# Group A of the mixer: the eight-tile projection portion of a query tile ahead of both heads' transposes instead of half a portion ahead of each

### What is the reference?

```python
def even_prompt(h, w_in, table, w_out):
    ...
    qa, ka, va, qb, kb, vb = [t.reshape(B, T, -1, HEAD_DIM) for t in split_cols(h @ w_in, EVEN_SPLITS)]
    q_pos, k_pos = band_positions(T, A_PAST_CHUNKS)
    oa = softmax_attend(qa.reshape(B, nc, CHUNK, A_HEADS, 1, HEAD_DIM),
                        band_gather(ka, A_PAST_CHUNKS), band_gather(va, A_PAST_CHUNKS),
                        rel_bias(table, q_pos, k_pos), band_mask(q_pos, k_pos, A_PAST_CHUNKS),
                        HEAD_DIM ** -0.5)
    ...
    ob = blocked_queries(lambda qblk, qp: stick_breaking(qblk, kb, vb, qp, pos), qb)
    y = jnp.concatenate([oa.reshape(B, T, -1), ob.reshape(B, T, -1)], axis=-1) @ w_out
```

### What was edited?

The eight input tiles of a query tile's portion are multiplied in one call ahead of the loop over the two heads. The transposes of the two heads then follow one another with no matmuls of the projection between them. The group D branch, which shares the loop, is as it was.

```diff
                 self.pe_scores(e, j, t + 1, (0, 1))
             if t:
                 self.pe_out(e, j, t - 1, more)
+            if self.kind == "A":
+                self.stream.products(e, j + 1, KT * t, KT * t + KT)
             for h in range(2):
-                if self.kind == "A":
-                    self.stream.products(e, j + 1, KT * t + 4 * h, KT * t + 4 * h + 4)
-                else:
+                if self.kind == "D":
                     self.project(e, j, 2 * t + h, more, 0)
                     self.project(e, j, 2 * t + h, more, 1)
                 self.pe_turn(e, j, 2 * t + h)
```

### Where does the old version spend its time?

One profiled execution on the slowest core, in us unless ns is written; L12 is line 12 of the kernel. 1 busy time (PEld: TensorE's weight loads), 2 busy tenths in 40 slices (PEclk: granted clock), 3 DMA queues, 4 the chain that ended last, 5 costly groups with the idle time before them and its releaser, 6 DMA issues. The chain is left out here.

```text
span 3140.5 us, 48800 instructions
## 1 busy us (share of the span) xinstructions
PE 2947.1 (94%) x17408; PEld 2581.3 (82%) x17408; DVE 1759.3 (56%) x3207; ACT 871.3 (28%) x2000; POOL 694.5 (22%) x396
## 2 busy tenths in 40 slices
PE   6999999998999999999989899888989999999997
PEld 4878777755999999999988755554579999999997
DVE  4444466653755556555555255666376555555556
ACT  3444444422211111111131144455241111111113
POOL 2111111101333223222331100000043232233323
PEclk8999999999999999999999999999999999999999
DMA  2111111001111111111011100000011111111111
GB/s 96 42 50 56 52 39 38 28 24 51 42 48 42 48 42 48 42 48 42 21 53 41 40 9 8 7 11 27 24 61 43 44 44 48 41 42 48 42 41 57
DMA packets 52847, 127.65 MB, mean 41 GB/s; under 512 B 11808, under 2 KB 20016, under 8 KB 52688
## 3 DMA queue, kind: packets, MB, share of 16 engines
q1 hardware_dynamic: 44208, 108.33, 10.7%
q0 software_dynamic: 5312, 16.80, 1.5%
q10 hardware_dynamic: 3168, 0.18, 0.1%
HBM read 111.52 MB, written 13.76 MB: 40 GB/s over the span
## 5 line engine op out<-in xcount | busy, mean ns | idle before, releaser
L1518 PE MATMUL ps<-hh,wh 128*128 128x384 f32 (+1 forms) x2096 | 689.9, 329 | 15.3 <-DVE hl L183 9.1
L1518 PE MATMUL ps<-hl,wh 128*128 128x384 f32 (+1 forms) x2096 | 688.8, 329 | 0.0
L1518 PE MATMUL ps<-hh,wl 128*128 128x384 f32 (+1 forms) x2096 | 688.2, 328 | 0.0
L1688 POOL TENSOR_TENSOR wl<-raw,wh 128x1024 fp32r<-128x1024 f32 x132 | 382.0, 2894 | 1014.3 <-ACT wh L1620 1014.3
L1518 PEld LDWEIGHTS ps<-hh,wh 128*128 128x128 f32 x2096 | 395.2, 189 | 19.7 <-DVE hl L183 10.9
L1518 PEld LDWEIGHTS ps<-hh,wl 128*128 128x128 f32 x2096 | 395.6, 189 | 0.0
L1518 PEld LDWEIGHTS ps<-hl,wh 128*128 128x128 f32 x2096 | 394.0, 188 | 0.4
L1620 ACT ACTIVATE wh<-raw 128x1024 fp32r<-128x1024 f32 x132 | 138.6, 1050 | 428.6 <-PE pot L1552 295.8
L1630 ACT ACTIVATE tail<-u 128x2 f32<-128x2 f32 x88 | 17.9, 203 | 713.3 <-DVE u L1744 713.3
L1762 DVE SCALAR_TENSOR_TENSOR gates<-u,par,gates 128x1090 f32<-128x1090 f32 x88 | 203.9, 2317 | 3.1
L430 PE MATMUL pot<-hh_mix,wh_mix 128*128 128x384 f32 (+1 forms) x504 | 182.5, 362 | 4.4 <-DVE k_next L468 2.5
(11 more groups left out here) (344 smaller groups left out, 5966.2 us busy)
## 6 DMA issues: line engine op xcount, KB each, us to landing
raw<-in_ffn_w SPq DMA_DIRECT2D x132, 512.0 KB, 3.2
w<-in_w SPq DMA_DIRECT2D x64, 256.0 KB, 2.6
raw_mix<-in_w SPq DMA_DIRECT2D x12, 512.0 KB, 3.5
w<-in_w_out SPq DMA_DIRECT2D x16, 256.0 KB, 2.7
strip<-in_bias POOLq DMA_DIRECT2D x5, 640.0 KB, 4.4
x<-in_x SPq DMA_DIRECT2D x4, 768.0 KB, 9.0
out_y<-x SPq DMA_DIRECT2D x4, 768.0 KB, 4.4
out_bv<-vt POOLq DMA_DIRECT2D x4, 512.0 KB, 3.9
```

The lines of the kernel that those rows point to most:

```text
L1518: mm = e.matmul(bank[:, 0:b - a], w[:, n % 3, k * P:(k + 1) * P], x[:, k, a:b], start=k == 0 and first, stop=k == KT - 1 and w is m.wl)
L1688: e.tensor_tensor(m.wl[:, n % 3, :], m.raw[:, n % 3, :], m.wh[:, n % 3, :].bitcast(F32), ALU.subtract).then_inc(self.low, 1)
```

### How long did it take before?

| what | value |
|---|---|
| median of 3 runs | 3142.59 us (3135.61 to 3146.33) |
| profiled execution, own time | 3142.83 us |
| span of its profile | 3140.5 us |
| PE busy | 2947.1 us, 94% of the span |
| DVE busy | 1759.3 us, 56% |
| ACT busy | 871.3 us, 28% |
| POOL busy | 694.5 us, 22% |

### Faster or slower?

New time over old: 1.0128, so slower.

The kernel with the change takes 3181.05 us (median of 4 runs, 3177.87 to 3182.72), against 3140.09 us for the kernel before beside it. The ratio is 1.0128 with a 95% interval of 1.0115 to 1.0141: slower by about 41 us. The profiled execution took 3182.43 us with a span of 3180.9 us, against 3140.5 us before.

The account below looks back on a forecast made before the run. The prediction took PE to bound group A. It summed 24 us (five-block tiles) + 16 us (smaller and last tiles) - 4 us (restarts) = +36 us, or 3179 us, with 3155 to 3197 in 8 of 10 cases.

Parts of the forecast that it names:

- PE sets the time in group A: Group A: PE is busy 96.09 of 100 us, so any wait added to PE goes to the end.
- Tiles of five blocks: Group A: second transposes wait 1.3 us, next scores 0.4 more, 0.2 returns; about 1.5 us for each of 16, 24 us.
- Tiles of one to four blocks: Group A: next front, ACT's copy and result's move lie exposed; 0.9 us each of 16, 16 us including four last tiles.
- Fewer restarts: Projection in group A: 36 restarts saved at about 0.1 us each, 4 us back.
- The last tile of a pass: Group A's four last tiles: 0.5 us slower each, counted within the 16 us for tiles of one to four blocks.
- The way to the other side: Group A: clock rises from 0.95 towards 1.00, returning 13 us, waits a third as long: 3142 us; faster 0.04, within 0.3% 0.06.

### Why was the prediction right?

**The outcome and its cause.** The change made the kernel slower by 1.28% (3140.09 to 3181.05 us) because it took away the PE work that had stood between the first head's transposes and two things that other engines release only after them: the second head's transposes, in tiles of five blocks, and the next tile's scores, in smaller tiles. Both waits are new, 19.6 and 12.7 us in group A. With the same undivided portion put between the two heads the kernel took 3139.93 us, the time of before (3142.08 us beside it); with three of the 24 matmuls put there it took 3160.72 us. So it is the place of the portion that costs, not its being in one piece. The forecast of 3179 us (3155 to 3197) came from this reading.

**PE sets the time in group A, so waits go to the end.** This held. PE was busy 96 of 100 us before and 86 after, with as many matmuls in the group (1861 counted in both); group A became 38 us longer and the kernel 41 us slower.

**Tiles of five blocks: 1.5 us each was forecast.** Taken by starts, from the first transposes to the next portion and without the half portion of before, a tile takes 4.71 us (393.47 to 398.18) against 3.19 us (355.17 to 360.54 is 5.37, less 2.18): 1.52 us more, and 1.49 to 1.57 us in the four such tiles of the last pass. Its parts differ a little: the second transposes start 1.46 us later (1.3 forecast), the scores another 0.21 us (0.4 forecast), and 0.15 us comes back around the output (0.2 forecast). The forecast let the second transposes start 0.07 us behind the end of the scaling, and the trace shows 0.24 us (395.16 to 395.40). The two errors nearly cancel for a reason: the scores wait for the next front on DVE, which ends 2.62 us after the start of the first transposes, as before (2.63 us), so what the second transposes lose more, the scores lose less.

DVE's program order makes only part of the wait, as altering that order alone showed: with the scaling ahead of the copy, the listed wait of 1.23 us became one of 0.67 us, for ACT's copy out of the first PSUM bank, and the kernel took 3169.87 us, 11 us less. The forecast did not name ACT's copy for these tiles. Its sum holds without it, because with the change as it is DVE's scaling ends later than that copy (395.16 against 394.70).

The Trainium skill, page "TensorE: Matmul & The Clock Gate", section "Architectural detail: the array is 16× 32×32, not 1× 128×128", says that ACT and DVE take their instructions strictly first in, first out, while PE can pull weight loads forward. The trace agrees: DVE stood idle for 5.01 us ahead of the copy and did not take the scaling behind it, although ACT, idle for 4.40 us, had done the exponential that it needs. Written ahead of the copy, the scaling ran early.

**Tiles of one to four blocks: 0.9 us each was forecast.** In the last pass they measure 0.91, 0.93, 0.96 and 0.98 us by the same reckoning (0.93 is 351.89 to 354.92 against 319.16 to 323.44 less the half portion's 2.18). The prediction named three causes, the front, ACT's copy and the move of the projection's result. Only the front shows, listed as 0.8 us in each of 16 waits: PE has no listed wait for the result's move, and the output's waits for ACT rose by only 1.3 us in the whole group, all of it in the last tiles of passes. The figure of 0.9 us was given without working from rows, so that it came so near is partly luck.

**Fewer restarts: 4 us was forecast to come back.** A portion in one piece takes 4.32 us from start to end against 4.38 to 4.40 us in two pieces (3.64 against 3.76 us where the matmuls have 322 columns instead of 384), about 0.1 us less, or some 3 us for 36 tiles.

**The last tile of a pass: 0.5 us was forecast.** It is 0.27 us where it was read: 1.60 us from the first transposes to the output, against 3.29 less 1.96 us before. So this term was nearly twice too large, at a cost of 1 us in the sum.

**The sum.** The terms as measured in the last passes, taken for all four, give 16 times 1.54, 16 times 0.95 and 4 times 0.27 us, less 3 us: 38 us, which is the lengthening of group A. The agreement is good to about 1 us, since passes that start at a lower granted clock, told of at the end, differ between the two profiles: by starts they cost 5.5 us in two passes before and 6.5 us in three passes after. The listed waits alone give 33.6 us, since they are counted from modelled ends of matmuls. The Trainium skill, page "Perfetto Trace Analysis", section "Tensor Engine Instruction (MATMUL, LD_WEIGHTS)", says the same of such ends: they are estimated, not observed. The trace bears it out: the wait listed as 1.23 us is 1.46 us by starts.

**The way to the other side.** The prediction held open that a rising granted clock and shorter waits might cancel the loss. Neither happened: over the four passes the mean granted clock is 0.95 before and 0.95 after, and the waits came at full length.

### What carries over to other kernels?

Independent work on the bottleneck engine is worth most between an instruction and the next one that waits for another engine's answer to it; put ahead of both, it covered neither wait here. Before moving such work, read the dependent chain from the trace in the old order (here 1.46 us of PE between the two transposes), and compare it with what would still stand in between: three matmuls gave back 20 us of 41, 24 gave back all. In an in-order helper engine look also for an instruction that does not need the late input but stands behind one that does. Expect from moving it only the distance to the next releaser: here it gave back 11 us, and then ACT's copy held the transposes.

### What did the runs show of the hardware beyond that?

The second to fourth passes of one kernel, which do the same work, differ by up to 2.8 us, before the change as after it. At the boundary of two passes PE waits (1.36 us, listed as ended by ACT's drain at the start of the pass, then 0.29 us for a copy of transposed values), and in some passes part of the first portion then runs at about half the pace. The listed waits of a boundary without it are much the same (1.31 and 0.29 us), so why the clock falls at one and not at another stays open. In the kernel after, the windows of a boundary with it and of one without:

```profile
core 0: us, PE busy (x) PEld busy (x) DVE busy (x) ACT busy (x) POOL busy (x), PEclk, DMA share, GB/s
330.00:344.00 14.00, 11.32 (x57) 9.09 (x56) 3.56 (x17) 4.42 (x15) 4.54 (x7) 0.63 0.29 94
172.00:188.00 16.00, 12.61 (x80) 9.78 (x79) 5.31 (x26) 7.01 (x24) 4.88 (x8) 0.89 0.30 90
```

and matmuls of that first portion at the low level, then one pair behind it at the high level (the timeline, PE):

```profile
339.69 0.52 PE L430 MATMUL pot<-hh_mix,wl_mix 128*128 128x384 f32 x1
340.01 0.52 PE L430 MATMUL pot<-hh_mix,wh_mix 128*128 128x384 f32 x1
...
343.63 0.34 PE L430 MATMUL pot<-hh_mix,wh_mix 128*128 128x384 f32 x1
343.81 0.34 PE L430 MATMUL pot<-hl_mix,wh_mix 128*128 128x384 f32 x1
```

They start 0.32 us apart, then 0.18 us: the levels of 1.2 and 2.4 GHz. In this portion 14 of the 24 matmuls go at the slower pace. The kernel before shows the same (0.62 around its second boundary, 0.86 around the last), so pass lengths of two kernels should be compared only between passes with the same start. The Trainium skill, page "TensorE: Matmul & The Clock Gate", section "Wait — 56ns, not 53.3ns?", gives the distance of two starts at the low level as the columns divided by 1.2 GHz; for 384 columns that is 0.32 us, and the trace agrees. At the high level it gives an estimate of 0.163 us, and here 0.175 us is measured.
